# Three modulation projections of a fused transformer step: as weighted sums on VectorE in the token stage, or as TensorE rows between the heads

## The chip, the core and the metric

The kernel runs on one core of a Trainium2 chip. The metric is the device time of one execution in microseconds (us), lower is better. The core's engines are TensorE (PE; its weight loads are listed as PEld), VectorE (DVE), ScalarE (ACT), GpSimd (POOL) and the DMA queues, of which SyncE (SP) issues nearly all.

## What is computed

One layer of a diffusion backbone on 640 tokens (128 context tokens, 512 latent ones) of width 1024. Cut to what matters here:

```python
mod_ctx = (silu(c_ctx)[None] @ w_mod + b_mod)      # (1, 6144)
mod_lat = (silu(c) @ w_mod + b_mod)                # (1, 6144)
# per token set:
sh1, sc1, g1, sh2, sc2, g2 = split(mod, 6)
h = rms_norm(x, norm1_w) * (1 + sc1) + sh1
y, k, v, s = mixer(h, ...)       # projections, scan heads, differential attention, branches
x = x + g1 * y
h = rms_norm(x, norm2_w) * (1 + sc2) + sh2
x = x + g2 * ec_moe(h, ...)      # 16 experts, each with its top tokens
```

The modulation has two rows (context, latent) of 6144 columns. The kernel cuts the columns into 12 pieces j = 0 to 11 of 512: pieces 0 to 3 are sh1 and sc1, 4 and 5 are g1, 6 and 7 are sh2, 8 and 9 are sc2, 10 and 11 are g2. Pieces 6 to 9 are wanted only in the second norm, long after the heads.

## The kernel before, in words

All matmuls of the large projections are done in three passes of rounded fp32 (`mm3`, lines 1728 to 1730): each weight piece of 1 MB is split into a high half (ScalarE, `hi`, line 934) and a low half (VectorE, `lo`, line 1196). The weights come through a ring of three raw buffers of 1 MB: SP's load of piece n waits until piece n - 3 has been used (`load`, line 730). The order of the work is a list written out by hand, STEPS, which every engine walks in program order; a second list, PIECES, sets the order of the loads.

The stages in the order of STEPS:

1. The first modulation pieces and the transposes of x.
2. The **token stage**: ten steps ("tok", g, s), n = 2g + s from 0 to 9, each 60 mm3 matmuls of 128x512 (5 token tiles, 4 chunks, 3 passes). Ahead of step n the piece of step n + 2 is split.
3. The **attention stage**: 20 head tiles ("da"), with mm3 groups of the gate projection (`half`, 24 matmuls of 128x320 each) between them.
4. The **scan heads** h = 0 to 3. Each has a diagonal ("diag", line 1920), seven levels ("lev", line 1928), then the states: transposes (line 1936), which wait for VectorE's product of line 1509, ScalarE's copy of them, and the updates (line 1943), which VectorE reads at lines 1525 and 1531; then "o" (lines 1953 and 1958). The projections of the next head stand between the levels. Between the transposes and the output of each head stands a gate group.
5. The merge of the branches, the output projection, the second norm and the routing.
6. The 16 experts, 12 MB of weights each.

A modulation piece is made in one of two ways:

- As a **row**: ("mod", j) is 8 matmuls with cond (128x2) as the weights and 512 moving columns (line 1822), 16 records in the profile; ScalarE copies the 2x512 row out (line 938, step "modr"), TensorE turns it into columns with 4 small transposes (`turn_row`, line 1740, step "modc"), and VectorE adds the bias into modc (line 1399, step "modv" or "modc"). Pieces 6, 7 and 8 are made so: 6 ahead of head 0's diagonal, 7 and 8 after the last level of heads 1 and 2, ahead of the transposes for the states.
- As a **sum**: ("sum", j, part) is VectorE's work alone: `weighted` adds up the rows of the piece, weighted with cond, one 128x512 product for each of 8 chunks and 2 token sets (lines 1313 and 1315), in four parts of four. What is left is the sum over the partitions, 8 matmuls with the summed 128x128 block as the weights and a single moving column of ones (line 1845, step "modc"). Piece 9 is made so in steps 6 and 7 of the token stage; 4 and 5 in the merge, with an all-ones matmul in place of this one.

## Time and profile before

| | |
|---|---|
| median of 3 runs | 1314.74 us (1314.35 to 1316.14) |
| the profiled execution | 1315.47 us, of which the profile's span is 1313.7 us |
| PE busy | 1242.7 us (95%) |
| DVE busy | 1012.9 us (77%) |
| ACT busy | 714.8 us (54%) |
| POOL busy | 346.1 us (26%) |
| mean granted clock | 0.977 |

Stretches of the span: token stage to 195 us, attention 195 to 340, heads 340 to 576, merge, output, second norm and routing 576 to 760, experts from 760 to the end. All times in the rows below are us from the start of the span. In a timeline row, what stands in brackets is how long the engine sat idle before it and which instruction ended that.

### The profile page before, as it was taken

The numbers are of one execution on the slowest core, as the hardware profiler recorded it, in microseconds if no ns is written. First come the engines' busy times: TensorE is split into PE (matmuls) and PEld (weight loads), VectorE is DVE, ScalarE is ACT, GpSimd is POOL, SyncE is SP. The second block draws the span as 40 slices with busy tenths as digits, with TensorE's granted clock in tenths as the row PEclk, the third lists the DMA queues.
The fourth block names the chain that finished last, engine by engine and source line by source line (L and its number), as shares of the span: only waits on it lengthen the run. The fifth ranks groups of instructions, "written<-read, shape, count | busy, mean of one in ns | idle before, by whom it ended". The sixth has DMA issues, their size and how long they took to land.

```text
span 1313.7 us, 17459 instructions
## 1 busy us (share of the span) xinstructions
PE 1242.7 (95%) x6497; PEld 928.9 (71%) x6497; DVE 1012.9 (77%) x970; ACT 714.8 (54%) x717; POOL 346.1 (26%) x192
## 2 busy tenths in 40 slices
PE   7999999999998999879899799999999999999995
PEld 2577888888978887779776366666666666666663
DVE  3776515655378888978956889999999999999993
ACT  3322225555365656453312377777777777777771
POOL 1022001111000010000000002656666656555322
PEclk9999999999999989889998799999999999999998
DMA  8712411113231133054644499999999999999991
GB/s 311 280 33 95 163 64 58 59 42 105 81 95 49 59 104 114 20 193 144 203 144 190 168 401 397 385 394 393 383 393 385 392 387 377 390 391 388 388 369 27
DMA packets 111855, 296.02 MB, mean 225 GB/s; under 512 B 7092, under 2 KB 33076, under 8 KB 111800
## 3 DMA queue, kind: packets, MB, share of 16 engines
q1 hardware_dynamic: 108280, 284.25, 57.9%
q0 software_dynamic: 3520, 11.01, 3.6%
q8 instruction: 37, 0.61, 0.2%
q14 instruction: 18, 0.15, 0.0%
HBM read 278.47 MB, written 16.78 MB: 225 GB/s over the span
## 4 chain that ended last, share of the span: by engine, by line
PE 48%; DVE 3%; DMA 1%; ACT 1%; issue 0%; POOL 0%; DVEq 0%; ACTq 0%; POOLq 0%
PE ps L1728 15%; PE ps L1729 15%; PE ps L1730 15%; PE ps L2045 1%; PE ps L1822 1%; PE ps L2061 1%; DVE arena L1315 1%; PE ps L2007 0%; PE ps L2020 0%; DMA arena<-in_w_out_dram 0%; DMA arena<-xn_rows,arena 0%; DVE w_lo L1196 0%; ACT w_hi L934 0%; DVE arena L1572 0%; DVE arena L1568 0%
## 5 line engine op out<-in xcount | busy, mean ns | idle before, releaser
L1728 PE MATMUL ps<-w_hi,act_hi 128*80 128x512 f32 (+1 forms) x856 | 340.7, 398 | 9.1 <-DVE arena L1224 3.0
L1647 DVE TENSOR_TENSOR w_lo<-arena,w_hi 128x2048 fp32r<-128x2048 f32 x144 | 325.5, 2286 | 22.4 <-ACT w_hi L1150 17.5
L1729 PE MATMUL ps<-w_lo,act_hi 128*80 128x512 f32 (+1 forms) x856 | 337.3, 394 | 0.0
L1730 PE MATMUL ps<-w_hi,act_lo 128*80 128x512 f32 (+1 forms) x856 | 336.5, 393 | 0.0
L1150 ACT ACTIVATE w_hi<-arena 128x2048 fp32r<-128x2048 f32 x135 | 258.7, 1920 | 93.8 <-PE ps L1730 93.8
L1728 PE MATMUL ps<-act_hi,w_hi 128*128 128x320 f32 x576 | 185.5, 322 | 6.4 <-DVE act_lo L1554 2.6
L1728 PEld LDWEIGHTS ps<-w_hi,act_hi 128*80 128x80 f32 (+1 forms) x856 | 138.8, 162 | 70.5 <-issue 4.2
L1730 PEld LDWEIGHTS ps<-w_hi,act_lo 128*80 128x80 f32 (+1 forms) x856 | 138.8, 162 | 59.3 <-issue 0.9
L1729 PE MATMUL ps<-act_lo,w_hi 128*128 128x320 f32 x576 | 180.3, 313 | 0.0
L1730 PE MATMUL ps<-act_hi,w_lo 128*128 128x320 f32 x576 | 180.1, 313 | 0.0
L1729 PEld LDWEIGHTS ps<-w_lo,act_hi 128*80 128x80 f32 (+1 forms) x856 | 139.0, 162 | 55.6 <-issue 1.3
L853 POOL TENSOR_SCALAR arena<-arena 128x1 f32<-128x1 f32 (+2 forms) x44 | 13.6, 308 | 446.7 <-ACT arena L1019 190.3
L1728 PEld LDWEIGHTS ps<-act_hi,w_hi 128*128 128x128 f32 x576 | 110.8, 192 | 8.4 <-DVE w_lo L1196 3.1
L1647 DVE TENSOR_TENSOR act_lo<-arena,act_hi 128x2048 fp32r<-128x2048 f32 x48 | 109.8, 2288 | 8.1 <-ACT act_hi L1150 6.1
L1196 DVE TENSOR_TENSOR w_lo<-arena,w_hi 128x2048 fp32r<-128x2048 f32 (+1 forms) x34 | 73.6, 2166 | 54.9 <-ACT w_hi L934 54.1
L899 POOL DMA_INDIRECT out_dram<-arena x16 | 73.1, 4568 | 146.9 <-DVE arena L1673 146.9
L938 ACT ACTIVATE arena<-ps 128x512 f32<-128x512 f32 (+5 forms) x81 | 49.0, 618 | 115.1 <-PE ps L1822 32.4
L1729 PEld LDWEIGHTS ps<-act_lo,w_hi 128*128 128x128 f32 x576 | 110.7, 192 | 0.0
L1730 PEld LDWEIGHTS ps<-act_hi,w_lo 128*128 128x128 f32 x576 | 110.3, 191 | 0.0
L1150 ACT ACTIVATE act_hi<-arena 128x2048 fp32r<-128x2048 f32 x45 | 86.4, 1921 | 36.4 <-PE ps L1730 36.4
L934 ACT ACTIVATE w_hi<-arena 128x2048 fp32r<-128x2048 f32 (+1 forms) x34 | 61.5, 1811 | 54.0 <-PE ps L1730 27.3
L895 POOL COPY arena<-arena 16x1 uint32 (+1 forms) x16 | 87.1, 5446 | 0.0
(217 smaller groups left out, 1753.0 us busy)
## 6 DMA issues: line engine op xcount, KB each, us to landing
arena<-in_w_exp_gate_dram SPq DMA_DIRECT2D x64, 1024.0 KB, 8.4
arena<-in_w_exp_up_dram SPq DMA_DIRECT2D x64, 1024.0 KB, 7.4
arena<-in_w_exp_down_dram SPq DMA_DIRECT2D x64, 1024.0 KB, 7.3
arena<-in_w_mod_dram SPq DMA_DIRECT2D x23, 1024.0 KB, 5.2
arena<-in_w_in_dram SPq DMA_DIRECT2D x18, 1024.0 KB, 5.3
arena<-in_w_in_dram SPq DMA_DIRECT2D x12, 512.0 KB, 5.2
gl_raw<-arena SPq DMA_DIRECT2D x32, 160.0 KB, 1.8
arena<-gl_raw SPq DMA_DIRECT2D x8, 640.0 KB, 10.1
```

The source lines that it names most:

```text
L853: link(g.tensor_scalar(out, ss, 1.0 / n, EPS, ALU.mult, ALU.add))
L895: g.tensor_copy(iscatc[0:CAP_CTX, 0:1], iC[0:CAP_CTX, bass.ds(e, 1)]).then_inc(s_icq, 1)
L899: g.indirect_dma_start(out=y_sample[0], out_offset=bass.IndirectOffsetOnAxis(ap=iscat[0:CAP_LAT, 0:1], axis=0), in_=ye[0:CAP_LAT, :], in_o ...
L934: a.activation(hl(key)[0][:, 0:w], rawv(key)[:, 0:w], ACT.Copy).then_inc(s_hi, 1)
L938: release(a.activation(dst, src, func, **kw), key)
L1150: a.activation(EWh[j % NEW], eraw[(j + 2) % NRE], ACT.Copy).then_inc(s_eh, 1)
L1196: v.tensor_tensor(l_[:, 0:w], rawv(key)[:, 0:w], h_[:, 0:w].bitcast(F32), ALU.subtract).then_inc(s_lo, 1)
L1315: ins = v.scalar_tensor_tensor(out=out, in0=w[:, kk, :], scalar=by, in1=out, op0=ALU.mult, op1=ALU.add)
L1647: v.tensor_tensor(EWl[sl], eraw[slot], EWh[sl].bitcast(F32), ALU.subtract).then_inc(s_el, 1)
L1728: t.matmul(out, sh, mh, start=start, stop=False)
L1729: t.matmul(out, sh, ml, start=False, stop=False)
L1730: return t.matmul(out, sl, mh, start=False, stop=stop)
```

## The change

Pieces 6, 7 and 8 become sums too, in the token stage with piece 9. The table SUM_AT says which halves of which pieces are summed after which token step: 6 after steps 4 and 5, 7 after step 6, 8 after steps 7 and 8, 9 after steps 8 and 9. Their sums alternate between two buffers of 1024 columns. The one-column matmuls of piece 6 come after token step 6, those of 7 after step 7, and those of 8 and 9 together after step 9. The six loads (1 MB each) move on SP's queue from between the heads' weights to between those of the token and gate projections, and the stores of gate rows that followed them are tied to other loads. The rows, copies and transposes of pieces 6 to 8 between the heads go.

```diff
-        wsum = {j: arena[:, o:o + 1024].rearrange("p (c n) -> p c n", c=2) for j, o in ((4, o_st), (5, o_mrow), (9, o_x + 11264))}
+        wsum = {j: arena[:, o:o + 1024].rearrange("p (c n) -> p c n", c=2) 
+                for j, o in ((6, o_x + 11264), (7, o_x + 10240), (8, o_x + 11264), (9, o_x + 10240), (4, o_st), (5, o_mrow))}
+        SUMMED = tuple(wsum)
...
+        SUM_AT = {4: [(6, 0)], 5: [(6, 1)], 6: [(7, 0), (7, 1)], 7: [(8, 0)], 8: [(8, 1), (9, 0)], 9: [(9, 1)]}
         for g in range(5):
             for s in range(2):
                 if (g, s) != (0, 0):
                     piece(("tok", g, s), [(0, 512, 4, rows(w_in, TOK[g], 512, 4 * s, 4))])
-                if g == 4:
-                    mod_piece(9, s)
+                for p in SUM_AT.get(2 * g + s - 2, ()):
+                    mod_piece(*p)
         for c in range(5):
             gl_piece(c)
+            for p in SUM_AT.get(c + 8, ()):
+                mod_piece(*p)
         head_pieces(0)
         gl_piece(5)
         head_pieces(1)
-        mod_pieces(6)
         gl_piece(6)
         head_pieces(2)
-        mod_pieces(7)
         head_pieces(3)
         gl_piece(7)
-        mod_pieces(8)
...
+            for j, s in SUM_AT.get(n, ()):
+                STEPS += [("sum", j, 2 * s), ("sum", j, 2 * s + 1)]
             if n in (6, 7):
-                STEPS += [("sum", 9, 2 * (n - 6)), ("sum", 9, 2 * (n - 6) + 1)]
-        STEPS.append(("modc", 9))
+                STEPS.append(("modc", n))
+        STEPS += [("modc", 8), ("modc", 9)]
...
-        STEPS += [("mod", 6), ("pre", 0), ("diag", 0)]
+        STEPS += [("pre", 0), ("diag", 0)]
...
-                    if h == 0:
-                        STEPS.append(("modr", 6))
...
-            elif h + 1 < H:
-                STEPS.append(("mod", 6 + h))
...
-                if h:
-                    STEPS.append(("modc", 6 + h))
...
-                      ("mod", 6, 0): (20, 21), ("mod", 6, 1): (22, 23), ("mod", 7, 0): (24, 25, 26), ("gl", 7): (27,), ("mod", 4, 0): range(28, 32)}
+                      ("gl", 6): (20, 21), ("f", 2): (22, 23), ("q", 3): (24, 25, 26), ("gl", 7): (27,), ("mod", 4, 0): range(28, 32)}
...
-                elif k == "modc" and st[1] == 9:
+                elif k == "modc" and st[1] >= 6:
+                    j = st[1]
                     pe.wait_ge(s_late, 80)
-                    begin(pe, ("modcol", 9))
-                    pe.wait_ge(*used[("mod", 9, 1)])
+                    begin(pe, ("modcol", j))
+                    pe.wait_ge(*used[("mod", j, 1)])
                     for q in range(4):
                         for c in range(2):
-                            ins = t.matmul(bank(5)[:, 2 * q + c:2 * q + c + 1], wsum[9][:, c, P * q:P * q + P], reset[:, 1:2], start=True, stop=True)
-                    wrote(ins, ("modcol", 9))
+                            out = bank(2 * colpair(j) + 1)[:, 2 * q + c:2 * q + c + 1]
+                            ins = t.matmul(out, wsum[j][:, c, P * q:P * q + P], reset[:, 1:2], start=True, stop=True)
+                    wrote(ins, ("modcol", j))
```

How the instructions move. First VectorE in the token stage, from the split after the last query and key norm (L1196, in the changed kernel L1183). L1313 and L1315 (L1300, L1302) are the weighted sums, L1399 (L1386) the bias add into modc. Before:

```order
L1196 TENSOR_TENSOR w_lo<-arena,w_hi 128x2048 x3
L1313 TENSOR_SCALAR arena<-arena 128x512 x2
L1315 SCALAR_TENSOR_TENSOR arena<-arena 128x512 x6
L1196 TENSOR_TENSOR w_lo<-arena,w_hi 128x2048
L1315 SCALAR_TENSOR_TENSOR arena<-arena 128x512 x8
L1196 TENSOR_TENSOR w_lo<-arena,w_hi 128x2048 x2
L1399 TENSOR_TENSOR arena<-ps,arena 128x8
```

and now, its first twelve rows:

```order
L1183 TENSOR_TENSOR w_lo<-arena,w_hi 128x2048
L1300 TENSOR_SCALAR arena<-arena 128x512 x2
L1302 SCALAR_TENSOR_TENSOR arena<-arena 128x512 x6
L1183 TENSOR_TENSOR w_lo<-arena,w_hi 128x2048
L1302 SCALAR_TENSOR_TENSOR arena<-arena 128x512 x8
L1183 TENSOR_TENSOR w_lo<-arena,w_hi 128x2048
L1300 TENSOR_SCALAR arena<-arena 128x512 x2
L1302 SCALAR_TENSOR_TENSOR arena<-arena 128x512 x14
L1386 TENSOR_TENSOR arena<-ps,arena 128x8
L1183 TENSOR_TENSOR w_lo<-arena,w_hi 128x2048
L1300 TENSOR_SCALAR arena<-arena 128x512 x2
L1302 SCALAR_TENSOR_TENSOR arena<-arena 128x512 x6
```

Every split is now followed by one or two halves of a piece, and the bias adds of pieces 6 and 7, which wait for TensorE, stand ahead of the next split (7) or between the sums.

Second, TensorE where the token stage ends: the last mm3 matmuls, the one-column matmuls (L1845, in the changed kernel L1834), and the first scores of the attention (L1793, L1780). Before:

```order
L1729 MATMUL ps<-w_lo,act_hi 128x512
L1730 MATMUL ps<-w_hi,act_lo 128x512
L1845 MATMUL ps<-arena 128x1 x8
L1793 MATMUL ps<-arena 128x128 x2
L1728 MATMUL ps<-act_hi,w_hi 128x320
```

and now:

```order
L1716 MATMUL ps<-w_lo,act_hi 128x512
L1717 MATMUL ps<-w_hi,act_lo 128x512
L1834 MATMUL ps<-arena 128x1 x16
L1780 MATMUL ps<-arena 128x128 x2
L1715 MATMUL ps<-act_hi,w_hi 128x320
```

Two groups stand here in place of one; one more group of 8 follows token step 6, and one follows step 7.

Third, TensorE at the end of head 1: the last level (L1928, in the changed kernel L1917), the row of piece 7 (L1822), the transposes for the states (L1936, L1925) and the updates (L1943, L1932). Before:

```order
L1729 MATMUL ps<-act_lo,w_hi 128x320
L1730 MATMUL ps<-act_hi,w_lo 128x320
L1928 MATMUL ps<-arena 128x128 x5
L1822 MATMUL ps<-arena 2x512 x8
L1936 MATMUL ps<-arena 128x128 x8
L1943 MATMUL ps<-arena 128x128 x8
L1728 MATMUL ps<-act_hi,w_hi 128x320
```

and now:

```order
L1716 MATMUL ps<-act_lo,w_hi 128x320
L1717 MATMUL ps<-act_hi,w_lo 128x320
L1917 MATMUL ps<-arena 128x128 x5
L1925 MATMUL ps<-arena 128x128 x8
L1932 MATMUL ps<-arena 128x128 x8
L1715 MATMUL ps<-act_hi,w_hi 128x320
```

Nothing stands between the last level and the transposes any more; the same holds for head 2, and ahead of head 0's diagonal.

## Rows read from the trace of the kernel before

**Rows 1.** The page, busy time of each engine and its share of the span.

```profile
PE 1242.7 (95%) x6497; PEld 928.9 (71%) x6497; DVE 1012.9 (77%) x970; ACT 714.8 (54%) x717; POOL 346.1 (26%) x192
```

**Rows 2.** Windows: stretch, length, then busy time of each engine (instructions), granted clock, DMA.

```profile
125.00:193.00 68.00, 68.00 (x303) 56.32 (x302) 22.79 (x21) 18.13 (x20) 0.00 (x0) 1.00 0.42 141
200.00:340.00 140.00, 136.53 (x960) 122.76 (x957) 74.43 (x140) 72.24 (x183) 22.64 (x40) 1.00 0.23 72
512.00:563.00 51.00, 41.44 (x258) 34.05 (x256) 44.57 (x52) 24.35 (x32) 4.03 (x3) 0.93 0.17 57
...
760.00:1313.00 553.00, 539.48 (x2516) 352.88 (x2514) 502.90 (x280) 389.67 (x234) 278.49 (x92) 0.99 0.97 367
```

**Rows 3.** Timeline of PE, end of the token stage: start, length, instruction.

```profile
193.16 1.84 PE L1845 MATMUL ps<-arena 128*128 128x1 f32 x16
194.93 0.49 PE L1793 MATMUL ps<-arena 64*128 64x128 f32 x4
```

**Rows 4.** Timeline of DVE, token steps 6 to 8.

```profile
143.59 1.00 DVE L1313 TENSOR_SCALAR arena<-arena 128x512 f32<-128x512 f32 x2
144.63 4.69 DVE L1315 SCALAR_TENSOR_TENSOR arena<-arena 128x512 f32<-128x512 f32 x6
...
156.84 6.26 DVE L1315 SCALAR_TENSOR_TENSOR arena<-arena 128x512 f32<-128x512 f32 x8
168.65 2.29 DVE L1196 TENSOR_TENSOR w_lo<-arena,w_hi 128x2048 fp32r<-128x2048 f32 x1 [5.56 <-ACT w_hi L934]
```

**Rows 5.** The page, DMA issues: count, size, us from issue to landing.

```profile
arena<-in_w_mod_dram SPq DMA_DIRECT2D x23, 1024.0 KB, 5.2
```

**Rows 6.** Timeline of ACT, the split in token step 5.

```profile
130.31 1.92 ACT L934 ACTIVATE w_hi<-arena 128x2048 fp32r<-128x2048 f32 x1 [4.41 <-DMA arena<-in_w_in_dram]
```

**Rows 7.** Timeline of PE, start of head 0.

```profile
361.55 7.03 PE L1822 MATMUL ps<-arena 128*2 128x512 f32 x16
368.51 1.38 PE L1920 MATMUL ps<-arena 128*128 128x128 f32 x10
...
374.69 0.41 PE L1740 MATMUL ps<-arena 2*128 2x2 f32 x4
375.55 1.35 PE L1928 MATMUL ps<-arena 128*128 128x128 f32 x10 [0.45 <-DVE arena L1399]
```

**Rows 8.** Timeline of DVE, start of head 0.

```profile
365.89 0.82 DVE L1492 TENSOR_TENSOR arena<-arena 128x640 f32<-128x640 f32 x1
370.03 0.82 DVE L1294 TENSOR_TENSOR arena<-ps,arena 128x640 f32<-128x640 f32 x1 [3.32 <-PE ps L1920]
...
375.23 0.17 DVE L1399 TENSOR_TENSOR arena<-ps,arena 128x8 f32<-128x8 f32 x1 [1.14 <-PE ps L1740]
```

**Rows 9.** Windows: clock after the idle times of PE, in heads 0 and 2.

```profile
408.60:412.20 3.60, 3.56 (x17) 3.59 (x18) 3.50 (x4) 2.37 (x3) 0.00 (x0) 0.54 0.15 50
477.00:484.00 7.00, 6.00 (x22) 6.00 (x23) 6.50 (x8) 2.31 (x3) 3.26 (x2) 0.51 0.44 150
```

**Rows 10.** Timeline of PE, end of head 1.

```profile
462.61 1.09 PE L1936 MATMUL ps<-arena 128*128 128x128 f32 x8
464.04 2.02 PE L1943 MATMUL ps<-arena 128*128 128x128 f32 x16 [0.34 <-ACT arena L938]
```

**Rows 11.** Timeline of DVE, end of head 1.

```profile
457.03 1.49 DVE L1509 TENSOR_TENSOR arena<-arena 128x1280 f32<-128x1280 f32 x1 [0.44 <-ACT arena L1060]
...
465.31 0.29 DVE L1525 COPY arena<-ps 128x128 f32<-128x128 f32 x1 [0.64 <-PE ps L1943]
```

**Rows 12.** Timeline of PE, end of head 0, the states.

```profile
408.64 3.55 PE L1943 MATMUL ps<-arena 128*128 128x128 f32 x16 [2.07 <-ACT arena L938]
```

**Rows 13.** Timeline of DVE, end of head 2.

```profile
512.43 1.49 DVE L1509 TENSOR_TENSOR arena<-arena 128x1280 f32<-128x1280 f32 x1 [0.43 <-ACT arena L1060]
...
522.33 0.29 DVE L1525 COPY arena<-ps 128x128 f32<-128x128 f32 x1 [2.26 <-PE ps L1943]
...
530.04 0.83 DVE L1491 TENSOR_TENSOR arena<-arena 128x640 f32<-128x640 f32 x1 [0.89 <-ACT arena L1053]
```

More of the change, by code:

```diff
@@ L400, in fused_step @@
                 if lv == 0:
-                    if h == 0:
-                        STEPS.append(("modr", 6))
                     if h == 1:
                         drain(26)
-                    if h == 0:
-                        STEPS.append(("modc", 6))
-                    if h >= 2:
-                        STEPS.append(("modv", 5 + h))
                     if h:
                         STEPS.append(("sqr", h - 1))
-                if lv == 1 and h == 0:
-                    STEPS.append(("modv", 6))
                 if lv == 1 and h:
@@ L430, in fused_step @@
                     drain(24)
-                else:
-                    STEPS.append(("modr", 6 + h))
             else:
@@ L637, in fused_step @@
             if k == "mod" and key[1] in wsum:
-                used[key] = (s_sum, 2 * (9, 4, 5).index(key[1]) + key[2] + 1)
+                used[key] = (s_sum, 2 * SUMMED.index(key[1]) + key[2] + 1)
             elif k == "mod":
@@ L971, in _ @@
                     evac(G2s[0:CAP, 0:512], ("g2", 10), src=bank(2)[0:CAP, :])
-                elif k == "modr":
-                    j = st[1]
-                    evac(mrow[0:2, :], ("modrow", j), src=bank(2 * modpair(j))[0:2, :])
                 elif k == "modg":
@@ L1320, in weighted @@
                             link(ins)
-                if part == 3 and j < 9:
+                if part == 3 and j < 6:
                     dve.wait_ge(s_brow, 16 * (j - 3))
@@ L1394, in _ @@
                     lo(st[1])
-                elif k == "modv" or k == "modc" and st[1] not in (6, 7, 8):
+                elif k == "modc":
                     j = st[1]
@@ L1405, in _ @@
                                                     in1=n1c[:, k0:k0 + 4].unsqueeze(2).broadcast_to([P, 4, 2]), op0=ALU.add, op1=ALU.mult))
-                    if j == 8:
+                    if j == 9:
                         link(v.scalar_tensor_tensor(out=A2, in0=modc[:, 32:40, :], scalar=1.0,
```

## The prediction

> **What bounds the kernel now.** I read the busy times first, then the windows by stage, then the timelines of PE, DVE and ACT where the change touches them. PE is busy 95% of the span [rows 1], but not alike everywhere, and the change moves work between two places with different limits. In the token stage PE is busy 68.00 of 68 us and DVE 22.79; the reader is to see that nothing there waits, so whatever PE gets in addition moves everything behind it. The attention stage is nearly as dense on PE (136.53 of 140 us). In heads 2 and 3 it is the other way: DVE is busy 44.57 of 51 us, PE 41.44. The experts are a block of 553 us with PE 539.48 us busy and the DMA engines at 0.97 [rows 2]; they start when the routing is done, so a microsecond gained or lost earlier reaches the end whole, provided that nothing between absorbs it. So the sum has two sides: what the token stage pays on PE, and what each of the three places at the heads gives back.
>
> **What is added in the token stage.** On PE: three groups of one-column matmuls. The group that is there now starts at 193.16 and the next instruction at 194.93 [rows 3], 1.77 us; three more are 5.3 us. They are paid in full: PE has no idle time there and the attention stage behind it is dense [rows 2]. That is the one sure term: **+5.3 us**.
>
> On DVE: a half with the first products takes 1.00 + 4.69 = 5.7 us, the other 6.3 us [rows 4], so 12 us for a piece and 36 us for three. DVE is idle 45.2 of the 68 us [rows 2], and the splits are made two steps ahead of their use. A token step is 60 of the 300 matmuls in 68 us, 13.6 us; the fullest DVE steps (6 and 8) hold a split of 2.3 us [rows 4] and two halves, 14.3 us, the others 8.6. A lag of 0.7 us against a lead of a whole step is nothing. Cost: 0, hidden under the mm3 matmuls; without that cover it would be up to 36 us. The bias adds of pieces 6 and 7 make DVE wait for PE's step 6 or 7. Behind them stand the next split and sums; for step 7 I count some 4 us of waiting, after which the split for two steps later is still about 10 us early. Cost 0.
>
> On SP: the loads of pieces 6 to 8 go in among those of the token and gate weights, and the ring of three now releases a buffer only after DVE's sum. Six more MB in this stretch bring its rate from 141 GB/s [rows 2] to about 230, while the experts draw 367. Where a load is late today (ACT's split waited 4.41 us for it [rows 6]), PE didn't wait. Walked through with loads of 5.2 us [rows 5], each split's piece lands 3 us or more before ACT wants it. Cost 0. The stores of gate rows keep buffers and order, and their new places on SP wait for splits that are already made.
>
> **What goes at head 0.** PE loses the row of piece 6, 7.03 us, and the transposes, 0.41 us, with the wait of 0.45 us after them [rows 7]. But the 7 us are not all a gain. The first level (L1928) needs DVE's product, which ends at 366.71 [rows 8]. Without the row the diagonal would run at once and the level start at 366.75 in place of 369.7, where the diagonal now makes way for it [rows 7]; that is 3.0 us earlier; with 0.86 us for transposes and wait that makes 3.85 us, and PE would sit idle some 3.8 us where it now works. DVE loses its idle 3.32 and 1.14 us [rows 8], so it doesn't hold PE up there.
>
> Then the clock. Behind idle time of PE the rows show it at the lower level: it is 0.54 (half of 2.4 GHz, with an edge) for 3.6 us after the 2.07 us for which PE waited at the end of head 0 [rows 9, 12], and 0.51 for 7 us in head 2. Half clock for 3.6 to 7 us is 1.6 to 3.3 us of PE's work lost. PE is dense through head 0 afterwards, so this comes off the gain: 0.6 to 2.3 us stay, 3.85 if the clock holds. I take **-1.5 us**, the middle of the first, as the idle time here is longer than that 2.07 us. The Trainium skill (TensorE: Matmul & The Clock Gate, "What's actually happening") says that throttled is the default state and activity releases it. By that rule the row of piece 6 was worth more than its result, and this speaks against the change. The trace agrees [rows 9].
>
> **What goes at the end of head 1.** The row of piece 7 stands ahead of the transposes for the states. These wait for DVE's product L1509, done at 458.52, and start at 462.61 [rows 10, 11]. So PE could be 4 us earlier, with an idle time of 2.9 us (the row's 7.03 less those 4.1) in place of the row. But DVE is what counts next: it waits only 0.64 us for the updates [rows 11], and then 0.89 us for ACT before the next head's first product, as in head 2 [rows 13]. At half clock the updates take 3.55 us against 2.02 [rows 10, 12], and the gate group behind them takes longer as well. ACT's chain hangs on that group, so I bound this place at +0.6 us (clock low through the gate group) and -1.7 us (0.64 + 0.89 and the bias add of 0.17). Near the lower clock: **-0.4 us**.
>
> **What goes at the end of head 2.** DVE's L1509 ends at 513.92, but DVE waits 2.26 us for the updates, which come behind PE's row, and then 0.89 us [rows 13]; two small operations (the bias add and the product for the second norm, 0.35 us) go. All of it is 3.5 us. With a low clock in updates and gate group ACT is later by 1 to 2 us, and 1.5 us stay. From here DVE bounds the heads [rows 2] and carries its lead on. I take **-2.2 us**.
>
> **The sum.** 5.3 - 1.5 - 0.4 - 2.2 = **+1.2 us**. The profiled execution took 1315.47 us with a span of 1313.7; it would come to 1316.7. It lies 0.7 us above the median of the runs, 1314.74, which would come to **1315.9 us**. A measurement of this kernel can tell about 0.2%, 2.6 us, from no change.
>
> **The rivals.**
>
> *The clock holds (faster).* If PE's idle times don't lower the clock where they now come, the gains are 3.85 + 1.7 + 3.5 = 9.0 us, and the sum -3.7 us: 1311.0 us. For it: a short wait costs no clock (after 0.34 us the updates take 2.02 us [rows 10]). Against it: 2.07 us did [rows 9, 12], and here idle times come in pairs, before the transposes and again until ACT has copied them. Chance 0.17, with what else could give more than I count.
>
> *The token stage pays more, the heads give less (slower).* Groups 8 and 9 stand back to back after step 9: 3.5 us in which PE loads weights and moves one column each. If the clock counts this as little work, the first matmuls of the attention stage run at half of it; for 3.6 us that is 1.8 us lost in a dense stage. One group alone didn't do this (the clock stays 1.00 in the window after it [rows 2]), so it decides from two groups on. With the gains at their low ends (0.6, -0.6, 1.5 us) the sum is 5.3 + 1.8 - 1.5 = +5.6 us: 1320.3 us. With one of the two only it is about +3 to +4 us. Chance 0.28 for over 2.6 us in this way.
>
> *A split comes late in the token stage (slower).* If a piece's load waits for DVE's sums so that its split misses its step, PE waits and its clock falls as well. The nearest row is the 4.41 us that ACT waited for DMA [rows 6]; once that, and 1.7 us of clock, would be some 6 us more, 1322 us. Each split has a lead of more than one step, so the chance is 0.05.
>
> *The moved work frees nothing.* If DVE and ACT bound all three places already, the gains are only the small operations, 1 us in all, and the sum is +4.3 us. It is held in the second rival; DVE's own idle times for PE [rows 8, 13] speak against it.
>
> **Numbers.** Forecast (within 2.6 us) 0.48, faster 0.19, slower 0.33. The likeliest case runs from 1313 to 1317.5. To hold the time 8 times in 10 the range takes in most of both sides: 1311 to 1320.
>
> **What would show it.** In the profile after: two single groups of L1834 in the token stage and one double, and no gap between the mm3 matmuls around them; the first attention scores 5.3 us later than at 194.93, about 200.2, and so the start of head 0. At head 0 an idle time of nearly 4 us after the diagonal, and a window of granted clock near 0.5 behind it. DVE's waits before L1294 and before the states' copies gone. PE idle about 2.9 us and about 1 us after the last levels of heads 1 and 2. The end of head 3's output 1 us later than today. I am wrong if the attention starts later than that by more than 1 us, if the clock is 1.00 behind the new idle times, or if DVE still waits for PE at the three places.

## The result, and the profile after

| | before | changed |
|---|---|---|
| median of 19 runs each, us | 1315.19 (1313.77 to 1317.19) | 1318.78 (1315.50 to 1320.39) |
| ratio to before, 95% interval | | 1.0023 (1.0017 to 1.0029) |
| profiled execution, us | 1315.47 | 1319.88 |
| its span, us | 1313.7 | 1317.8 |

The change makes the kernel slower by 0.23%, some 3.0 us. That is just over the 2.6 us that the prediction called "no change" (the interval runs from 2.2 to 3.8 us, so it may also lie just under), inside its range, and beyond its likeliest case (1313 to 1317.5). It is the size that the second rival gave for "one of the two only", +3 to +4 us.

The busy times and the line of granted clock on the page of the changed kernel, to set beside [rows 1]:

```profile
span 1317.8 us, 17485 instructions
...
PE 1235.3 (94%) x6485; PEld 937.4 (71%) x6485; DVE 1046.9 (79%) x1018; ACT 713.1 (54%) x714; POOL 339.9 (26%) x192
...
PEclk9999998999989979889998799999999999999998
```

PE is 94% busy in place of 95%, in a span that is 4.1 us longer. These totals don't say where. The timeline of PE does (start, duration, engine, line, operation, tile, shapes, in brackets the idle time ahead and what ended it), from the token stage to the last head:

```profile
153.84 1.84 PE L1834 MATMUL ps<-arena 128*128 128x1 f32 x16
...
198.31 4.05 PE L1834 MATMUL ps<-arena 128*128 128x1 f32 x32
202.29 0.80 PE L1780 MATMUL ps<-arena 64*128 64x128 f32 x4
...
371.47 1.28 PE L1909 MATMUL ps<-arena 128*128 128x128 f32 x10
376.78 2.50 PE L1917 MATMUL ps<-arena 128*128 128x128 f32 x10 [4.03 <-DVE arena L1479]
...
466.53 1.09 PE L1925 MATMUL ps<-arena 128*128 128x128 f32 x8 [2.86 <-DVE arena L1496]
469.27 3.75 PE L1932 MATMUL ps<-arena 128*128 128x128 f32 x16 [1.65 <-ACT arena L928]
...
521.57 1.09 PE L1925 MATMUL ps<-arena 128*128 128x128 f32 x8 [1.24 <-DVE arena L1496]
...
530.75 0.68 PE L1942 MATMUL ps<-arena 128*128 128x128 f32 x4 [0.88 <-DVE arena L1518]
```

The windows of the same places (stretch, length, then busy time of PE, PEld, DVE, ACT and POOL with counts, granted clock, share of the DMA engines, GB/s):

```profile
125.00:198.00 73.00, 72.71 (x342) 60.65 (x341) 56.59 (x70) 19.27 (x23) 0.00 (x0) 1.00 0.63 208
198.00:203.00 5.00, 5.00 (x39) 4.69 (x37) 0.63 (x4) 1.88 (x2) 0.00 (x0) 0.84 0.00 0
203.00:209.00 6.00, 6.00 (x26) 5.83 (x24) 2.40 (x12) 1.12 (x6) 0.00 (x0) 0.57 0.01 3
209.00:215.00 6.00, 6.00 (x38) 4.93 (x39) 2.53 (x6) 2.87 (x7) 0.00 (x0) 1.00 0.08 27
...
372.80:376.70 3.90, 0.00 (x0) 0.00 (x0) 1.62 (x2) 3.38 (x5) 0.00 (x0) 0.84 0.12 42
376.70:384.00 7.30, 7.22 (x34) 7.22 (x35) 7.00 (x8) 3.69 (x5) 0.00 (x0) 0.62 0.00 0
...
469.20:473.00 3.80, 3.73 (x17) 3.76 (x18) 3.66 (x5) 2.40 (x3) 0.00 (x0) 0.50 0.02 4
524.30:526.30 2.00, 1.98 (x17) 2.00 (x18) 1.93 (x3) 1.97 (x3) 0.00 (x0) 1.00 0.00 0
```

And the timeline of DVE:

```profile
122.00 2.29 DVE L1183 TENSOR_TENSOR w_lo<-arena,w_hi 128x2048 fp32r<-128x2048 f32 x1
...
133.84 2.29 DVE L1183 TENSOR_TENSOR w_lo<-arena,w_hi 128x2048 fp32r<-128x2048 f32 x1 [3.91 <-ACT w_hi L924]
...
171.25 0.17 DVE L1386 TENSOR_TENSOR arena<-ps,arena 128x8 f32<-128x8 f32 x1 [5.85 <-PE ps L1834]
...
376.82 0.82 DVE L1281 TENSOR_TENSOR arena<-ps,arena 128x640 f32<-128x640 f32 x1
...
394.67 0.83 DVE L1478 TENSOR_TENSOR arena<-arena 128x640 f32<-128x640 f32 x1 [2.69 <-ACT arena L1040]
...
472.64 0.29 DVE L1512 COPY arena<-ps 128x128 f32<-128x128 f32 x1
...
480.66 0.82 DVE L1478 TENSOR_TENSOR arena<-arena 128x640 f32<-128x640 f32 x1 [1.19 <-ACT arena L1040]
...
527.68 0.29 DVE L1512 COPY arena<-ps 128x128 f32<-128x128 f32 x1
...
534.55 0.83 DVE L1478 TENSOR_TENSOR arena<-arena 128x640 f32<-128x640 f32 x1
```

The starts of the same instruction in both profiles give the lag of the changed kernel at each place, and the differences between neighbours what each stretch cost or gave:

| marker | before | changed | lag | step |
|---|---|---|---|---|
| DVE split early in the token stage | 120.54 | 122.00 | +1.46 | +1.5 |
| last group of one-column matmuls | 193.16 | 198.31 | +5.15 | +3.7 |
| first attention scores | 194.93 | 202.29 | +7.36 | +2.2 |
| scores of the second head pair | 199.06 | 209.05 | +9.99 | +2.6 |
| row or diagonal at head 0 | 361.55 | 371.47 | +9.92 | -0.1 |
| output of head 0 | 415.64 | 423.58 | +7.94 | -2.0 |
| output of head 1 | 469.43 | 477.07 | +7.64 | -0.3 |
| first level of head 3 | 531.78 | 536.29 | +4.51 | -3.1 |
| output of head 3 | 570.75 | 574.80 | +4.05 | -0.5 |
| end of the span | 1313.7 | 1317.8 | +4.1 | 0 |

So the reader is to see four things. First, 1.5 us of the lag are there by 122 us, before any instruction of PE that the change touches, and they arise near 28 us: the clock is 0.73 from 25 to 30 us in this profile and 1.00 in that of before. That low stretch stands in some profiles and not in others whose instructions are the same up to there (below), so I don't count it as a cost of the change. Secondly, the token stage pays 3.7 us for the two single groups and 2.2 us more for the double one (4.05 us where one took 1.84 [rows 3]). Thirdly, behind the double group the clock falls: 0.84, then 0.57 from 203 to 209 us, where [rows 2] show 1.00 from 200 on. PE is busy 5.00 of 5 and 6.00 of 6 us there, so the loss hides in longer matmuls: 24 mm3 matmuls of the first gate group lie between 203.02 and 209.12 (6.1 us), and between 195.35 and 199.13 before (3.8 us). Fourthly, the three places at the heads give back 5.9 us together, and from head 3's output on nothing changes.

The runs confirm that part of this depends on the execution. The 19 of the changed kernel fall in steps: three take 1315.5 to 1315.9 us with a mean granted clock of 0.973, five 1316.6 to 1317.7 at 0.971, eleven 1318.6 to 1320.4 at 0.967 to 0.969. The profiled one is of the last sort.

### The profile page after: what moved, and what is told of

Its sections match the earlier page's. It is cut to its first block, busy times and chain, and to the rows that moved or that the text cites. A ratio compares the mean times of both kernels' runs of the same rounds, so it can differ in the third digit from the quotient of the medians.

```text
span 1317.8 us, 17485 instructions
## 1 busy us (share of the span) xinstructions
PE 1235.3 (94%) x6485; PEld 937.4 (71%) x6485; DVE 1046.9 (79%) x1018; ACT 713.1 (54%) x714; POOL 339.9 (26%) x192
## 4 chain that ended last, share of the span: by engine, by line
PE 48%; DVE 3%; DMA 1%; ACT 1%; issue 1%; POOL 0%; DVEq 0%; ACTq 0%; POOLq 0%
PE ps L1715 15%; PE ps L1716 15%; PE ps L1717 15%; PE ps L2034 1%; PE ps L1809 1%; PE ps L2050 1%; DVE arena L1302 1%; PE ps L1996 0%; PE ps L2009 0%; DMA arena<-in_w_out_dram 0%; DMA arena<-xn_rows,arena 0%; ACT w_hi L924 0%; DVE arena L1559 0%; DVE arena L1555 0%; DVE w_lo L1183 0%
## 5 line engine op out<-in xcount | busy, mean ns | idle before, releaser
L928 ACT ACTIVATE arena<-ps 128x512 f32<-128x512 f32 (+3 forms) x78 | 47.3, 619 | 109.1 <-PE ps L1717 28.9
L1183 DVE TENSOR_TENSOR w_lo<-arena,w_hi 128x2048 fp32r<-128x2048 f32 (+1 forms) x34 | 73.6, 2167 | 22.5 <-ACT w_hi L924 21.7
L1715 PE MATMUL ps<-act_hi 128*80 128x512 f32 x192 | 75.0, 391 | 0.0
```

Of the source, the lines that this page charges most:

```text
L928: release(a.activation(dst, src, func, **kw), key)
L1183: v.tensor_tensor(l_[:, 0:w], rawv(key)[:, 0:w], h_[:, 0:w].bitcast(F32), ALU.subtract).then_inc(s_lo, 1)
L1715: t.matmul(out, sh, mh, start=start, stop=False)
```

## The experiments

Each run stands beside runs of the kernel before on the same chip, whose medians were 1315.48 (first four), 1315.32 (next four), 1315.03 (e9 and e10) and 1315.34 us (e11 and e12). Ratios are to these; their intervals reach 0.06 to 0.14% to either side.

| kernel | pieces summed | other | median, us | ratio (95%) |
|---|---|---|---|---|
| changed | 6, 7, 8 | 8 and 9 double | 1318.78 | 1.0023 (1.0017 to 1.0029) |
| e1_apart | 6, 7, 8 | all groups single | 1315.79 | 1.0001 (0.9991 to 1.0010) |
| e2_double9 | none | group 9 issued twice | 1318.23 | 1.0020 (1.0011 to 1.0029) |
| e3_norows | left out | | 1310.55 | 0.9965 (0.9952 to 0.9979) |
| e4_only8 | 8 | | 1311.76 | 0.9975 (0.9964 to 0.9986) |
| e5_only6 | 6 | | 1314.84 | 0.9999 (0.9990 to 1.0008) |
| e6_fill3 | 6, 7, 8 | single, filled | 1313.21 | 0.9978 (0.9969 to 0.9987) |
| e7_s68_fill | 6, 8 | filled | 1310.74 | 0.9964 (0.9951 to 0.9978) |
| e8_only8_pq | 8 | projection moved | 1311.19 | 0.9973 (0.9962 to 0.9984) |
| e9_only7 | 7 | | 1315.48 | 0.9997 (0.9988 to 1.0006) |
| e10_s68_fill_pq | 6, 8 | both | 1309.88 | 0.9963 (0.9950 to 0.9977) |
| e11_s68 | 6, 8 | | 1313.94 | 0.9990 (0.9980 to 0.9999) |
| e12_s78 | 7, 8 | | 1316.09 | 1.0003 (0.9994 to 1.0011) |

**The theories.** Mine after the profile: the excess is the double group and the low clock behind it, and the heads give about what I had counted. The rival: the groups cost their 1.8 us each and no more, and the missing microseconds come from chance or from heads that give less than counted. Every kernel has one profile, so where a clock is read below it is that of one execution.

### e1: the groups apart

The same sums, the group of piece 8 after step 8 (its group then stands alone), and 9 alone after step 9. Against the changed kernel:

```diff
-            if n in (6, 7):
+            if n in (6, 7, 8):
                 STEPS.append(("modc", n))
-        STEPS += [("modc", 8), ("modc", 9)]
+        STEPS += [("modc", 9)]
```

> The changed kernel with one thing moved: the one-column group of piece 8 stands after token step 8, alone, and only that of piece 9 after step 9. Theory (the double group of 4.05 us lowers the clock, and the first gate group of the attention then takes 6.1 us in place of 3.8): four single groups, no low clock between 195 and 215 us, the start of head 0 some 2.5 us earlier than in the changed kernel, about 1316 to 1317 us in all. Rival (the low clock there comes from the one-column groups as such, or by chance): a low stretch stands behind one of the single groups as well, and the time stays at about 1318.8.

Measured: 1315.79 us, 1.0001, about 2.9 us less than the changed kernel, and the intervals don't meet. PE's timeline and the windows of e1_apart:

```profile
151.72 1.84 PE L1834 MATMUL ps<-arena 128*128 128x1 f32 x16
...
199.81 0.49 PE L1780 MATMUL ps<-arena 64*128 64x128 f32 x4
```

```profile
198.00:203.00 5.00, 5.00 (x40) 4.82 (x39) 2.56 (x14) 3.00 (x8) 0.00 (x0) 1.00 0.01 3
203.00:209.00 6.00, 6.00 (x40) 5.04 (x39) 2.12 (x4) 2.16 (x6) 0.00 (x0) 1.00 0.08 27
```

The same work is in it and the clock is 1.00 where it was 0.84 and 0.57. The first scores start at 199.81, head 0 at 366.35, 4.8 us behind before and not 9.9. Of these 5.1 us between the two profiles 2.1 are there at the first group (151.72 against 153.84), up to which both kernels do the same work; the other 3.0 come behind it, as many as the runs show. So it is the grouping, not the number of one-column matmuls, that cost these 3 us. Of them 0.4 are the double group's own time (4.05 us against twice 1.84); that the rest is the low clock is read from the two profiles. The runs agree in direction: their mean granted clock is 0.972 here and 0.969 in the changed kernel.

### e2: the double group alone

The kernel before, with the 8 matmuls of piece 9's group issued twice:

```diff
-                    for q in range(4):
+                    for q in [0, 1, 2, 3] * 2:
```

> The kernel before with the 8 one-column matmuls of piece 9 issued twice in a row; nothing else changes and the rows between the heads stay. Theory: +2.2 us for the second group and +2.3 us for half clock behind the double one, so 1315.2 + 4.5 = 1319.7 us. Rival (a double group costs its own time only): 1317.4 us and a clock of 1.00 behind it.

Measured: 1318.23 us, 1.0020, +2.7 us in place of the expected +4.5. PE's timeline and the windows of e2_double9:

```profile
194.43 3.74 PE L1845 MATMUL ps<-arena 128*128 128x1 f32 x32
198.09 0.80 PE L1793 MATMUL ps<-arena 64*128 64x128 f32 x4
```

```profile
194.40:198.00 3.60, 3.60 (x33) 3.57 (x31) 0.00 (x0) 1.88 (x2) 0.00 (x0) 0.97 0.00 0
198.00:203.00 5.00, 5.00 (x21) 4.76 (x22) 2.68 (x13) 1.12 (x6) 0.00 (x0) 0.50 0.00 0
203.00:209.00 6.00, 6.00 (x36) 5.23 (x36) 1.82 (x3) 0.97 (x2) 0.00 (x0) 0.86 0.09 30
```

The double group takes 3.74 us, 1.9 more than the single one, and behind it 5 us run at 0.50, the lower of the two levels throughout; the first gate group takes 6.4 us in place of 3.8. Nothing else of the change is in this kernel, so here the low clock stands behind the double group alone. The span is 4.0 us longer than that of before. Of that, 1.2 us are there by 121.78 us (120.54 before), from the low stretch near 28 us; the double group adds 1.9 and the stretch from the scores to head 0 another 2.9; the heads, whose work is the same in both, give 2.1 back, since low stretches fall elsewhere (the updates of head 0 take 2.02 us in place of 3.55 [rows 12]). Without the early 1.2 us that is +2.8, and the runs say +2.7.

By the time alone this run doesn't decide: the rival's +2.2 us (1317.4) lies inside the interval, which runs from 1.4 to 3.8 us, and the mean granted clock of the runs is 0.977 in both kernels. What speaks against the rival is the clock of 0.50 in the profile. The kernel before has low stretches of its own (0.66 from 80 to 85 us in its profile), and a low stretch behind the group can in part stand in for one of those. No run puts a double group between two token steps, so whether it needs two groups together or the place at the end of the token stage counts as well is not shown.

### e3: without the rows

The pieces 6 to 8 aren't made at all, no load, split, row or sum; their columns are filled from the bias:

```diff
-        mod_pieces(6)
...
-        STEPS += [("mod", 6), ("pre", 0), ("diag", 0)]
+        STEPS += [("pre", 0), ("diag", 0)]
...
+                        link(v.tensor_copy(modc[:, 24:36, :], bcol[:, 24:36].unsqueeze(2).broadcast_to([P, 12, 2])))
```

> The head side alone: the kernel before without pieces 6, 7 and 8 at all, no loads, no rows, no sums; the modulation columns of these pieces hold the bias alone, so that part of the computation is left out (one small VectorE operation fills them). Theory: the heads give back what the changed kernel shows there, 1.9 us at head 0, 0.4 at head 1 and 3.5 at head 2, 5.8 us in all, though 21 us of PE's rows are gone: 1309.4 us. Rival (what the heads give depends on the phase of the clock, and the places share one slack): under 3 us or over 8 us.

Measured: 1310.55 us, 0.9965, -4.6 us by the ratio and -4.9 by the medians, 1 us less than the 5.8 expected. This is what the removal gives with nothing put in its place: three rows of 7.03 us, 21 us of PE's busy time, were worth 5. PE's timeline of e3_norows at the three places:

```profile
361.33 1.28 PE L1912 MATMUL ps<-arena 128*128 128x128 f32 x10
366.63 1.53 PE L1920 MATMUL ps<-arena 128*128 128x128 f32 x10 [4.03 <-DVE arena L1484]
...
455.41 1.09 PE L1928 MATMUL ps<-arena 128*128 128x128 f32 x8 [2.86 <-DVE arena L1501]
458.14 3.75 PE L1935 MATMUL ps<-arena 128*128 128x128 f32 x16 [1.65 <-ACT arena L929]
...
510.43 1.09 PE L1928 MATMUL ps<-arena 128*128 128x128 f32 x8 [1.25 <-DVE arena L1501]
513.17 2.02 PE L1935 MATMUL ps<-arena 128*128 128x128 f32 x16 [1.65 <-ACT arena L929]
```

The idle times ahead of the first levels are the same as in the changed kernel, 4.03, 2.86 and 1.25 us: they belong to the missing rows and not to the sums. Behind the 4.03 us the first level takes 1.53 us here and 2.50 us in the changed kernel; the sixteen updates of head 1 take 3.75 us in both, where they took 2.02 at full clock [rows 10]. Where the low stretch begins is thus not fixed by the idle time alone.

### e4, e5 and e9: one piece each

The piece is summed after steps 4 and 5 and its group comes after step 6; the other two stay rows. For piece 8:

```diff
+                if g == 3:
+                    mod_piece(8, s)
...
-        mod_pieces(8)
...
+            if n in (4, 5):
+                STEPS += [("sum", 8, 2 * (n - 4)), ("sum", 8, 2 * (n - 4) + 1)]
...
+            if n == 6:
+                STEPS.append(("modc", 8))
```

> The kernel before with piece 8 alone made as a sum (in token steps 4 and 5, its one-column group after step 6); pieces 6 and 7 stay rows between the heads. Theory: one group costs 1.85 us, the end of head 2 gives 3.5 us: 1.6 us faster than the kernel before, 1313.6 us. Rival (the gain at head 2 needed the earlier start that heads 0 and 1 gave, or is half of that when the clock falls): no change or slower.

> The kernel before with piece 6 alone made as a sum (in token steps 4 and 5, its one-column group after step 6); pieces 7 and 8 stay rows. Theory: the group costs 1.85 us in the token stage and head 0 gives back 1.5 to 2.5 us, since PE sits idle 4 us there and then runs at half clock: within 1 us of the kernel before. Rival (the 7 us of the row are worth more than the changed kernel's profile shows): 2 us faster or more.

> The kernel before with piece 7 alone made as a sum (token steps 4 and 5, group after step 6); 6 and 8 stay rows. Theory: the group costs 1.85 us and the end of head 1 gives back 0.4 us in the changed kernel's profile, so 1.4 us slower than the kernel before, about 1316.8 us. Rival (the end of head 1 gives as much as that of head 2, 3.5 us or more): 2 us faster.

Measured: piece 8 alone 0.9975, -3.3 us; piece 6 alone 0.9999, -0.1 us; piece 7 alone 0.9997, -0.4 us. So piece 8 does almost all that is to be had. PE's first levels of heads 2 and 3, before and in e4_only8, one fence each:

```profile
474.76 1.38 PE L1928 MATMUL ps<-arena 128*128 128x128 f32 x10 [0.81 <-DVE arena L1492]
...
531.78 1.38 PE L1928 MATMUL ps<-arena 128*128 128x128 f32 x10 [0.81 <-DVE arena L1492]
```

```profile
475.50 1.38 PE L1934 MATMUL ps<-arena 128*128 128x128 f32 x10 [0.81 <-DVE arena L1497]
...
528.29 1.38 PE L1934 MATMUL ps<-arena 128*128 128x128 f32 x10 [1.28 <-DVE arena L1497]
```

The time between them falls from 57.02 to 52.79 us, 4.2 us for a group of 1.8. It is the place where DVE, the engine that bounds these heads, waited for PE's row (2.26 and 0.89 us [rows 13]). But this stretch depends on where low clock falls in the execution, with the row and without: with it the stretch took 57.0 and 57.3 us in two profiles (before, e5) and 55.9 in two others (e2, e9); without it 53.7 to 54.0 us in four (the changed kernel, e1, e3, e11), 53.2 in e7 and 52.6 to 52.8 in five (e4, e6, e8, e10, e12). So single profiles give anything from 1.9 to 4.7 us for this place, and about 3 when the longer is set against the longer or the shorter against the shorter.

The run came out 1.8 us below the 1313.6 us expected, which had counted 3.5 us for head 2. In the profile head 2 gives 4.7 us up to head 3's output, and head 0, which the edit doesn't touch, gives 1.0 us more, as its updates take 2.02 us in place of 3.55 [rows 12]. For pieces 6 and 7 the row's removal and the group's cost cancel; for 6 this was expected (within 1 us of before), piece 7 came out 1.8 us better than expected.

### e6: the gap at head 0 filled

e1_apart, with 24 mm3 matmuls of head 1's projection taken from later in head 0 and put where the row of piece 6 was, ahead of the diagonal:

```diff
-        STEPS += [("pre", 0), ("diag", 0)]
+        STEPS += [("pf", 1, 1, 0), ("pre", 0), ("diag", 0)]
...
+            if h == 0:
+                todo.remove(("pf", 1, 1, 0))
```

> All three pieces as sums with single groups (as in e1_apart), and one projection half of head 1 (24 mm3 matmuls, 3.8 us) issued ahead of head 0's diagonal, where the row of piece 6 stood, in place of between two levels. Theory: head 0 loses to idle time and half clock; filled, the first level runs at full clock, so PE gets the 3.8 us back between the levels and head 0 ends 2 to 4 us earlier than in e1_apart, 1312 to 1313.5 us. Rival (DVE and ACT set the levels' pace by then): less than 1 us.

Measured: 1313.21 us, 0.9978, 0.23% or 3.0 us less than e1_apart. PE's timeline of e6_fill3 at head 0:

```profile
372.31 1.28 PE L1919 MATMUL ps<-arena 128*128 128x128 f32 x10
374.10 1.38 PE L1927 MATMUL ps<-arena 128*128 128x128 f32 x10 [0.51 <-DVE arena L1490]
...
408.13 1.09 PE L1935 MATMUL ps<-arena 128*128 128x128 f32 x8 [1.87 <-DVE arena L1507]
...
411.29 3.75 PE L1942 MATMUL ps<-arena 128*128 128x128 f32 x16 [2.06 <-ACT arena L936]
```

and the same updates in e1_apart:

```profile
411.37 2.02 PE L1932 MATMUL ps<-arena 128*128 128x128 f32 x16 [2.07 <-ACT arena L928]
```

The idle time ahead of the first level is 0.51 us in place of 4.03, and the level takes 1.38 us in place of 2.50, at full clock. At the end of the head PE now waits 1.87 us for DVE and again 2.06 us for ACT, and the updates behind take 3.75 us, where e1's took 2.02. So in these two profiles little of the gain is made in head 0: counted from the first scores, its output starts only some 0.5 us earlier than in e1 (217.1 against 217.6 us), where 2 to 4 us were expected, and 2.8 us more come behind it. In the pair e7 and e11, which differ by the same matmuls, it is 1.6 us by head 0's output and 1.5 behind. What the runs show is that 24 matmuls of work that has to be done in any case are worth 3 us more at this place than between the levels; which of the heads give it isn't shown. The prediction's judgment holds: the removed row was in part filler, and what PE does in its place decides what the removal gives.

### e7, e11, e8, e10 and e12: combinations

e11 sums 6 and 8 and keeps 7 as a row; e7 is e11 filled as e6 is. e8 is e4 with the last half projection for head 3 put after level 6 of head 2, and e10 is e7 with that. e12 sums 7 and 8. The table of e11 and e7, and the line that moves the half in e8 and e10:

```diff
+        SUM_AT = {4: [(6, 0)], 5: [(6, 1)], 6: [(8, 0)], 7: [(8, 1)], 8: [(9, 0)], 9: [(9, 1)]}
...
-                if todo:
+                if todo and (lv == 6 if len(todo) == 1 and h in (2,) else True):
```

> Pieces 6 and 8 as sums, 7 as a row between heads 1 and 2, single groups after steps 6 and 8, and the same projection half ahead of head 0's diagonal. Theory: without piece 7's sum a group of 1.85 us goes that gave back only 0.4 us: 1.4 us faster than e6_fill3, and faster than e4_only8 by what the filled head 0 gives over one group, 1 to 2 us, so about 1310.5 us. Rival: the piece 7 row and its group are worth the same, and the time is that of e6_fill3.

> As e4_only8, with the last projection half of head 3 (24 mm3 matmuls) moved from behind level 5 to behind level 6 of head 2, where the row of piece 8 stood. Theory: PE waited there for DVE in any case (1.2 us and 1.7 us) and the clock was full afterwards, so little is to be had: within 1 us of e4_only8's 1311.8 us. Rival (the updates come earlier or the levels suffer): 1 us or more either way.

> e7_s68_fill with the last projection half of head 3 behind level 6 of head 2, as in e8_only8_pq. Theory: the two edits stand at different heads and add up, 0.3 to 0.6 us faster than e7_s68_fill's 1310.7 us. Rival (the half is noise): 1310.7 us or above.

> Pieces 6 and 8 as sums, 7 as a row, single groups after steps 6 and 8, no filling of head 0: e7_s68_fill without its projection half. If the parts add up (only 6: 0, only 8: -3.3 us against the kernel before), 1311.7 us, and the filling is worth 1 us of e7_s68_fill's -4.5. If a second piece takes away from the first (the three singly give -3.8 us, together as e1_apart +0.1), 1313 us or more.

> Pieces 7 and 8 as sums, 6 as a row, single groups after steps 6 and 8. If the parts add up (only 7: -0.4, only 8: -3.3 us), 1311.4 us. If the lead that the end of head 1 gives is lost at the start of head 2 (in the profiles the stretch from head 2's first level to head 3's is 52.8 us with piece 8 alone and 54.0 us with all three), 1312.5 us or more.

Measured: e7 0.9964, e10 0.9963, e8 0.9973, e11 0.9990, e12 1.0003. Three things follow.

The filling is worth 0.26%, 3.4 us, with pieces 6 and 8 summed (e7 against e11), and 0.23% with all three (e6 against e1). The moved projection half (e8, e10) does nothing that can be measured: e8 against e4 and e10 against e7 differ by 0.02 and 0.01%; for e10 0.3 to 0.6 us had been expected.

The version to take is e7, or e10, which is the same in size: pieces 6 and 8 summed in single groups, 7 left as a row between heads, and the gap at head 0 filled with work from later in that head. At 1309.9 to 1310.7 us it is 0.36 to 0.37% faster than the kernel before, as much as e3 gained by leaving the pieces out (with nothing put into its gaps), and some 0.6% faster than the changed one.

The effects don't add. Alone, pieces 6, 7 and 8 give -0.1, -0.4 and -3.3 us, -3.8 together; e1_apart has all three and is at +0.1. 6 and 8 (e11) should give -3.4 and give -1.3; 7 and 8 (e12) should give -3.7 and give +0.4. The profiles of three of the kernels with more than one piece show part of a reason, a low clock behind a *single* group. The windows of e7, e11 and e12, one fence each:

```profile
198.20:203.60 5.40, 5.40 (x28) 5.17 (x27) 2.68 (x13) 1.12 (x6) 0.00 (x0) 0.68 0.00 0
```

```profile
200.00:205.00 5.00, 5.00 (x27) 4.88 (x26) 2.75 (x14) 1.16 (x7) 0.00 (x0) 0.66 0.00 0
```

```profile
200.00:205.00 5.00, 5.00 (x26) 4.88 (x25) 2.82 (x14) 1.22 (x7) 0.00 (x0) 0.66 0.00 0
```

They stand at 0.66 to 0.68 where e1, e3 to e6, e8 to e10 and before show no low clock. At 0.66 to 0.68 over 5 us 1.6 to 1.7 us are lost. But e1 has the most groups and no low clock there in its profile, and is still 3.9 us above the sum of the parts. And e10, with the same groups at the same places as e7, has 1.00 there. There is one profile for each kernel, so how often a low stretch falls there in each kernel isn't known. Each ratio is uncertain by 1 to 2 us, three or four of them set against each other by a little over 2: the 2.1 us of e11 may be chance, the 3.9 of e1 and 4.1 of e12 hardly. Why the pieces together are worth 2 to 4 us less than apart stays open.

## Why the prediction came out as it did

**The groups: the step that failed.** Of its "three more are 5.3 us" the prediction said "the one sure term". The two single groups cost 1.85 us each, as counted. The third, behind another without mm3 matmuls between them, costs 2.2 us, 5.9 in all. What made the term wrong is that it took a group as finished when it ended. Behind the double group the clock was low (0.84, then 0.57) and 2.6 us more were lost by the next scores, 2.3 of them in the first gate group, in a stage where PE is nearly always busy. I had this mechanism with nearly this price (1.8 us), "it decides from two groups on", but in the rival and not in the sum. e1 shows it by the runs: with the groups apart the clock of the profile holds (1.00) and the time falls by 2.9 us. e2 supports it: with the double group alone in the old kernel the clock is 0.50 and the time rises by 2.7, though its interval also holds the group's own 1.9 to 2.2 us. The prediction's own sign, "if the attention starts later than that by more than 1 us", was met in the profile, 202.29 against 200.2, but only by the low stretch near 28 us, which put in 1.5 of these 2.1 us; the loss that counts came one gate group later, where no sign had been set. The Trainium skill (TensorE: Matmul & The Clock Gate, "What's actually happening") describes the throttled state as the default that activity releases. The idle times at the heads agree with it (0.62 behind 4.03 us at head 0). The rows behind the double group go another way: the profile has PE busy 5.00 of 5 and 6.00 of 6 us there and busy throughout the 4.05 us ahead, with one-column matmuls, and the clock fell all the same; behind single groups at that place it didn't fall in nine of twelve profiles.

**DVE in the token stage: right.** It is 56.59 of 73 us busy where it was 22.79 of 68 [rows 2], and PE doesn't wait: 72.71 of 73 us, and no gap ahead of an mm3 matmul. The wait for PE's step 7 that I counted at "some 4 us" is 5.85 us, and nobody waits for what is behind it. **SP and the DMAs: right.** They move 208 GB/s from 125 to 198 us (some 230 were foreseen). At 131.81 ACT's split waited 4.45 us for its load, where it waited 4.41 before [rows 6], and at 133.84 DVE's split waited 3.91 us for ACT; PE waited for neither.

**Head 0: right, undersized by a little.** Foreseen were 1.5 us of gain, an idle time of some 3.8 us and half clock behind it. It gave 2.0 us (3.1 in e1's profile, whose updates ran at full clock), PE is idle 4.03 us, the clock is 0.62 over the next 7.3 us, and the first level takes 2.50 us. DVE, freed of its waits ahead of L1294, later waits 2.69 us for ACT. e6 shows the counterpart, 3 us back in all when the idle time is filled.

**Head 1: right.** Foreseen 0.4 us, given 0.3. PE's idle time is 2.86 us (foreseen 2.9) and the updates take 3.75 us at a clock of 0.50. DVE's wait of 0.64 us [rows 11] is gone, and 1.19 us for ACT stand behind it, where the prediction had seen ACT as what comes next. In the profiles of e6, e9 and e12 the same removal gave 1.2 to 1.3 us here (52.5 to 52.6 us from output to output in place of 53.79), so 0.3 is one execution's figure.

**Head 2: right mechanism, term too small.** "-2.2 us" was 3.5 us less what a low clock takes from ACT. But here the clock held: 1.00 from 524.3 to 526.3 us, which the updates fill, after 1.24 us of idle time ahead of the transposes. DVE's waits of 2.26 and 0.89 us [rows 13] went whole, and the place gave 3.1 us by head 3's first level and 0.5 more by its output. I had applied the low clock to all three idle times alike, also to the shortest. The prediction had named this as a sign of being wrong, "if the clock is 1.00 behind the new idle times"; at this one place it was.

**The sum.** In the profile: +5.9 (groups), +2.6 (clock behind them), -5.9 (heads) are +2.6 us, and 1.5 us of a low stretch near 28 us make the +4.1 of the span. The prediction's terms were +5.3 and -4.1. Its two errors, 2.6 + 0.6 too little paid and 1.8 too little given back, partly cancel, and that is luck: a term that was called sure had left out more than a third of what the token stage paid, and with the heads at the 4.1 us foreseen the time would have been some 1319.1 us, still in the range, but near its end. Without the low stretch near 28 us the terms make +2.6 us; the runs say +3.0 by the ratio and +3.6 by the medians, and which part of the difference is that stretch, coming more often in one kernel than in the other, isn't shown.

**From the end of the heads on: right.** The lag at head 3's output is that of the end, as foreseen, though it is 4.05 us and not 1.

## What to carry to other kernels

Ask of each removed block of work on one engine who was waiting for its end: taking out the row of piece 8, which held up DVE, the bound of its stretch, gave 3.3 us over the cost of its group, while those of pieces 6 and 7, just as long, gave back about what their groups cost, because PE then waited for DVE. Where the removal leaves an engine idle, move real work into the gap in the same edit (3 us here), and take only the pieces that pay. A group of one-column matmuls can have a price that isn't in its own rows: in this kernel it paid to keep such groups short and apart. Look at the granted clock of the 5 to 10 us behind them, where PE reads as fully busy and only the clock column and the length of the next group tell.

## What the hardware showed that I had not expected

- A low clock behind work and not behind idle time: after 3.74 to 4.05 us of 128x1 matmuls, with PE busy throughout, 5 to 6 us at 0.50 to 0.57. A single group of 1.84 us at the same place was followed by a low stretch in three profiles (0.66 to 0.68 over some 5 us) and not in nine. Behind single groups between token steps none was seen: from 125 to 193 us the clock is 1.00 in every profile.
- Low stretches that come in some executions of a kernel and not in others: from 25 to 35 us in the profiles of the changed kernel, e2, e6, e11 and e12 and in no other (1.5 us in the changed kernel), though all run the same instructions there; from 80 to 85 us at 0.66 to 0.75 in ten profiles and at 1.00 in four (e1, e5, e7, e8). The runs of the changed kernel differ by up to 5 us in steps, along with the mean clock, so a difference of 1.5 us at one place of two single profiles is no effect of an edit until the instructions ahead of it are seen to differ.
- The clock after an idle time of PE isn't decided by its length alone: 4.03 us were followed by a level of 2.50 us in the changed kernel and of 1.53 us in e3; the wait of 1.24 us at head 2 and the 1.65 us behind it by updates at full clock (2.02 us). Behind the wait of 2.06 to 2.07 us at the end of head 0, from which the prediction took its half clock, the updates took 2.02 us in five profiles (e1, e2, e4, e5, e8) and 2.58 to 3.75 us in eight.
